# Eight conditioning calls in the scan's steps, and the norms' roots on quarter columns

**Trace summary.** The page is one execution under the profiler, slowest core; times in us unless marked ns, Lnnn a source line. Parts: engine busy times, 40 slices in busy tenths (PEclk is TensorE's granted clock), DMA queues, the critical chain, the costliest instruction groups (busy, mean ns, idle before and its releaser), DMA issues.

```text
span 3877.4 us, 79435 instructions
## 1 busy us (share of the span) xinstructions
PE 3638.0 (94%) x34172; PEld 3042.3 (78%) x34172; DVE 1930.2 (50%) x3404; ACT 1105.3 (29%) x2541; POOL 1173.6 (30%) x997
## 2 busy tenths in 40 slices
PE   6999999889899999999997999999899999999997
PEld 4778888777777888888885779888677778888885
DVE  3355556555565333333357355566455564444446
ACT  3454234344322111111114453242444231111112
POOL 1431100155205232323222331200354144434442
PEclk8999999899899999999998999999898999999998
DMA  4240000100100111111111220000100101111111
GB/s 186 88 168 33 29 23 12 55 4 4 62 22 33 35 42 34 41 36 40 38 48 55 88 110 12 23 23 23 40 4 4 66 33 55 43 50 47 43 54 55
DMA packets 30695, 180.47 MB, mean 47 GB/s; under 512 B 2624, under 2 KB 8256, under 8 KB 15168
## 3 DMA queue, kind: packets, MB, share of 16 engines
q1 hardware_dynamic: 29104, 173.53, 12.1%
q10 hardware_dynamic: 1296, 2.61, 0.2%
HBM read 167.74 MB, written 8.39 MB: 45 GB/s over the span
## 4 chain that ended last, share of the span: by engine, by line
PE 81%; DVE 9%; ACT 4%; issue 2%; POOL 1%; DMA 1%; PEld 1%; ACTq 0%; PEldq 0%; POOLq 0%; DVEq 0%; SPq 0%
PE ps L1506 39%; PE ps L866 10%; PE ps L876 7%; PE ps L899 4%; PE ps L1002 3%; PE ps L1044 2%; PE ps L1335 2%; PE ps L1344 1%; PE ps L1309 1%; PE ps L908 1%; PE ps L1372 1%; PE ps L1405 1%; PE ps L1087 1%; PE ps L1109 1%; DVE Yn L2547 1%
## 5 line engine op out<-in xcount | busy, mean ns | idle before, releaser
L1506 PE MATMUL ps<-Yn_parts,ring_parts 128*128 128x512 f32 (+1 forms) x3888 | 800.0, 367 | 2.2 <-DVE Yn_parts L2813 1.9
L1506 PEld LDWEIGHTS ps<-Yn_parts,ring_parts 128*128 128x128 f32 x3888 | 671.5, 189 | 129.1 <-DVE Yn_parts L2813 5.3
L1506 PE MATMUL ps<-temp_parts,ring_parts 128*128 128x512 f32 (+1 forms) x2560 | 732.2, 372 | 9.0 <-DVE Hn_parts L2760 4.9
L3120 POOL TENSOR_TENSOR ring_parts<-ring,consts 128x2048 fp32r<-128x2048 f32 x62 | 286.2, 4617 | 1094.5 <-DMA ring<-in_ff 1094.5
L1506 PEld LDWEIGHTS ps<-temp_parts,ring_parts 128*128 128x128 f32 x2560 | 464.2, 189 | 98.2 <-DVE Hn_parts L2760 7.0
L2707 DVE SCALAR_TENSOR_TENSOR Xn<-ps,mods,Xn 128x256 f32<-128x256 f32 (+1 forms) x364 | 251.8, 692 | 554.3 <-PE ps L1506 497.8
L866 PE MATMUL ps<-ring_parts,Xn_parts 128*128 128x256 f32 x2560 | 506.2, 293 | 22.0 <-DVE Hn_parts L2291 15.5
L1506 PE MATMUL ps<-Hn_parts,ring_parts 128*128 128x512 f32 (+1 forms) x1280 | 470.8, 368 | 0.0
L2094 ACT ACTIVATE Yn<-ps 128x256 f32<-128x256 f32 (+1 forms) x160 | 88.5, 553 | 1243.9 <-PE ps L1506 1243.9
L866 PEld LDWEIGHTS ps<-ring_parts,Xn_parts 128*128 128x128 f32 x2560 | 418.8, 196 | 26.0 <-issue 21.3
L866 PE MATMUL ps<-ring_parts,Hn_parts 128*128 128x256 f32 x1280 | 367.7, 287 | 0.0
(11 more groups left out here) (351 smaller groups left out, 5492.4 us busy)
## 6 DMA issues: line engine op xcount, KB each, us to landing
ring<-in_ff SPq DMA_DIRECT2D x64, 1024.0 KB, 4.8
ring<-in_ada SPq DMA_DIRECT2D x22, 2048.0 KB, 9.0
ring<-in_halves SPq DMA_DIRECT2D x26, 1024.0 KB, 4.8
Xn<-in_x SPq DMA_DIRECT2D x2, 2560.0 KB, 9.9
Hn<-in_ada SPq DMA_DIRECT2D x2, 2048.0 KB, 20.8
Xn<-in_x SPq DMA_DIRECT2D x2, 2048.0 KB, 20.7
kept_x<-Xn SPq DMA_DIRECT2D x4, 1024.0 KB, 4.4
Xn<-kept_x SPq DMA_DIRECT2D x2, 2048.0 KB, 9.8
```

The costliest lines, as they stand in the source:

```text
L1506: m = pe.matmul(ps[:, bank, 0:hi - lo], w[a][:, k, j * P:(j + 1) * P], x[b][:, k, lo:hi], start=(k == 0 and part == 0), stop=(k == k_n - 1 ...
L3120: link(TT(by(half_hi[s]), by(half[s]), spread(ones, 1, HALF // P), ALU.mult))
```

**Old kernel.**

| what | value |
|---|---|
| time, median of 3 runs | 3881.83 us (3877.06 to 3886.8) |
| profiled execution, its own time | 3879.24 us |
| its span in the profile | 3877.4 us |
| TensorE products (PE) | 3638.0 us busy, 94% |
| TensorE weight loads (PEld) | 3042.3 us, 78% |
| VectorE (DVE) | 1930.2 us, 50% |
| ScalarE (ACT) | 1105.3 us, 29% |
| GpSimd (POOL) | 1173.6 us, 30% |
| chain of work that ended last | PE 81%, DVE 9%, ACT 4%, issue 2% |
| DMA, mean over the span | 47 GB/s |

**Computes.**

```python
for layer in range(DEPTH):                       # DEPTH = 2
    sh1, sc1, g1, sh2, sc2, g2 = split(silu(c) @ ada_w[layer] + ada_b[layer], 6)
    # csh1 ... cg2: the same with c_ctx
    y, yc = token_mixers(x * (1 + sc1) + sh1, xc * (1 + csc1) + csh1, ...)
    x = layer_norm(ALPHA * x + g1 * (y @ w_out[layer]), ln1_g, ln1_b)
    x = layer_norm(ALPHA * x + g2 * squared_relu_mlp(x * (1 + sc2) + sh2, w_ff1, w_ff2), ln2_g, ln2_b)
    ...
```

**Change tried.** Four conditioning calls of each layer (vectors 2 to 5) are made in the scan: in each of steps 0 to 7 or so one chunk's rows, ScalarE's copy and half a turn, and every second step VectorE's addition. Layer 0 keeps two calls in latent attention, layer 1 none. The chunk lies in the half of `Xn` that the scan does not use, so x is loaded again after the calls. The rope product stays in the last step only. The variance of a segment is now laid on four groups of 32 partitions, a quarter of the columns each; root and reciprocal work on a quarter of the columns, and four products ("wide") spread the result again. The diff is cut to its core.

```diff
-ADA_WITH = [[(0, 2), (0, 3), (0, 4), (0, 5), (1, 0), (1, 1)], [(1, 2), (1, 3), (1, 4), (1, 5)]]
+ADA_WITH = [[(1, 0), (1, 1)], []]
+ADA_SCAN = (2, 3, 4, 5)
...
+        "group_row": a == 32 * np.arange(4)[None, :],
...
+            def on_step(what, s_):
+                return [(what, s_, 0, s_ - 1)] if 1 <= s_ <= 2 * len(ADA_SCAN) else []
+            def conds(s_):
+                return [("cond", s_, 0, c) for c in range(len(ADA_SCAN)) if s_ == 2 * c + 2]
...
-                plan += u(1) + late("off", 0) + late("off", 1) + soon("pk", 0)
+                plan += u(1) + on_step("keep", s_) + late("off", 0) + late("off", 1) + soon("pk", 0)
...
-                plan += u(4) + soon("pk", 1) + one("reach", s_, 1) + soon("atm", 1)
+                plan += [u(4)[0]] + on_step("turn", s_) + [u(4)[1]] + conds(s_) + soon("pk", 1) + one("reach", s_, 1) + soon("atm", 1)
...
-                plan += [("b", s_, 0, 0)] + soon("seed", 0) + soon("start", 1) + soon("mask", 1) + soon("seed", 1)
+                plan += [("b", s_, 0, 0)] + on_step("rows", s_ + 1) + soon("seed", 0) + soon("start", 1) + soon("mask", 1) + soon("seed", 1)
...
                 sp.wait_ge(sems["x_free"], L + 1)
                 load(mine[PREP_HALVES])
+                for j in range(2 * len(ADA_SCAN)):
+                    if j:
+                        sp.wait_ge(sems["ada_rows"], rows_before(L, j))
+                    sp.dma_start(Xn[:, 0:KT * CW], d["ada"][rows_before(L, j)]).then_inc(sems["ada_in"], 16)
+                sp.wait_ge(sems["ada_mm"], rows_before(L + 1, 0) // 2)
...
-                    if what == "seed" and s_ and q == 0:
+                    if what == "rows":
+                        pe.wait_ge(sems["ada_in"], 16 * (rows_before(L, lv + 1) - ADA_RING))
+                        for k in range(KT):
+                            g = 32 * (k % 4)
+                            for bank, at_col, c0, c1 in ((0, P, 0, CW - P), (1, P, CW - P, CW)):
+                                m = pe.matmul(ps[g:g + 32, bank, at_col:at_col + c1 - c0], silu_c[:, 2 * k:2 * k + 32], scan_chunk[:, k, c0:c1],
+                                              start=(k < 4), stop=(k >= 4), skip_group_check=True)
+                        m.then_inc(sems["ada_rows"], 1)
+                    if what == "turn":
+                        pe.wait_ge(sems["ada_kept"], rows_before(L, lv + 1))
+                        pe.wait_ge(sems["u_ysb1"], nth("u_ysb1", 4 * s_ + 4))
+                        for j in range(4):
+                            at_col = 2 * P + 2 * (4 * (lv % 2) + j)
+                            m = pe.matmul(ps[:, 3, at_col:at_col + 2], scan_kept[:, lv % 2, j * P:(j + 1) * P], cst["pick"],
+                                          start=True, stop=True, skip_group_check=True)
+                        if lv % 2:
+                            m.then_inc(sems["ada_mm"], 1)
+                    if what == "seed" and s_ == NT - 1 and q == 0:
                         pe.matmul(ps[:, 0, P:512], ident, rope_row[:, 0:512 - P], start=(q == 0), stop=True, skip_group_check=True)
...
                     if what == "b":
                         pe.wait_ge(sems["u_inv0"], nth("u_inv0", 2 * s_ + 1))
+                        if s_:
+                            pe.wait_ge(sems["ada_sum"], rows_before(L, min(2 * len(ADA_SCAN), s_ - s_ % 2)) // 2)
...
             def var_of(c, bank, of, lo, hi):
-                pe.matmul(ps[:, bank, 0:hi - lo], cst["quarter"].broadcast_to([P, P]), of[:, 0, lo:hi], start=True, stop=True).then_inc(sems["ln_var"], tally("ln_var"))
+                for n_, r in enumerate(blocks32):
+                    m = pe.matmul(ps[r, bank, 0:w_], cst["quarter"].broadcast_to([P, 32]), of[:, 0, lo + n_ * w_:lo + (n_ + 1) * w_],
+                                  start=True, stop=True, skip_group_check=True)
+                m.then_inc(sems["ln_var"], tally("ln_var"))
+            def wide_of(c, bank, of, lo, hi):
+                pe.wait_ge(sems["ln_inverse"], nth("ln_inverse", c + 1))
+                for n_ in range(4):
+                    m = pe.matmul(ps[:, bank, n_ * w_:(n_ + 1) * w_], cst["group_row"][:, n_:n_ + 1].broadcast_to([P, P]), of[:, 1, lo:lo + w_],
+                                  start=True, stop=True, skip_group_check=True)
+                m.then_inc(sems["ln_wide"], tally("ln_wide"))
...
+                    if what == "keep":
+                        act.wait_ge(sems["ada_rows"], rows_before(L, lv + 1))
+                        A(scan_kept[:, lv % 2, 0:CW - P], ps[:, 0, P:CW], ACT.Copy)
+                        A(scan_kept[:, lv % 2, CW - P:CW], ps[:, 1, P:2 * P], ACT.Copy).then_inc(sems["ada_kept"], 1)
...
-                    root_of(c, 4 + c, mix_eps, ps[:, 4 + c, 0:hi - lo])
+                    root_of(c, 4 + c, mix_eps, ps[:, 4 + c, 0:(hi - lo) // 4])
...
-                root = ps[:, bank, 0:w_]
                 dve.wait_ge(sems["ln_root"], nth("ln_root", c + 1))
-                link(dve.reciprocal(root, root))
+                dve.reciprocal(of[:, 1, lo:lo + w_], ps[:, bank, 0:w_]).then_inc(sems["ln_inverse"], tally("ln_inverse"))
-            def scale_of(bank, lo, hi):
+            def scale_of(c, bank, lo, hi):
+                dve.wait_ge(sems["ln_wide"], nth("ln_wide", c + 1))
...
+                    if what == "cond":
+                        ada(L, ADA_SCAN[lv], 3, 2 * P)
```

More of the change, by code:

```diff
@@ L42 @@
 SCAN_MASKS = LEVELS + 1
-ADA_WITH = [[(0, 2), (0, 3), (0, 4), (0, 5), (1, 0), (1, 1)], [(1, 2), (1, 3), (1, 4), (1, 5)]]
+ADA_WITH = [[(1, 0), (1, 1)], []]
+ADA_SCAN = (2, 3, 4, 5)
+ADA_RING = 4 + 2 * sum(len(calls) for calls in ADA_WITH)
 PREP_HALVES, OUT_HALVES = 11, 4
@@ L225 @@
     "phase", "chain_pe", "chain_act", "chain_dve", "chain_pool",
-    "chunk_in_0", "chunk_in_1", "last_in", "half_in_0", "half_in_1", "up_used", "down_used", "split", "h_high", "h_split", "hidden", "consts_in", "early_in", "x_in", "params_in", "weights_in", "qk_parts", "out_done",
+    "chunk_in_0", "chunk_in_1", "last_in", "half_in_0", "half_in_1", "up_used", "down_used", "split", "h_high", "h_split", "hidden", "consts_in", "early_in", "ada_in", "weights_in", "qk_parts", "out_done",
     "w_high", "w_split", "half_free", "x_free", "x_back", "x_part_0", "x_part_1", "x_part_2", "x_part_3", "ln_out", "o_split", "silu_ready", "ada_rows", "ada_kept", "ada_mm", "ada_sum", "h_lat",
-    "prod", "evac_act", "evac_dve", "relu", "sq_done", "ln_mean", "ln_centred", "ln_square", "ln_part", "ln_kept", "ln_var", "ln_root",
+    "prod", "evac_act", "evac_dve", "relu", "sq_done", "ln_mean", "ln_centred", "ln_square", "ln_part", "ln_kept", "ln_var", "ln_root", "ln_inverse", "ln_wide",
     "ln_sum", "ln_moved", "out_free", "ln_scaled", "fold", "h_seg", "x_seg",
@@ L233 @@
     "r_kz", "r_kv", "r_state", "r_stage", "r_o",
-    "g_tanh", "g_veps", "g_rstd", "g_y",
+    "g_tanh", "g_veps", "g_y",
     "c_y", "sel_in", "d_wide", "dn_ready", "d_sq", "d_sum", "d_root", "d_norm", "dn_gates",
@@ L252, in build @@
         cshape = {"ident": 128, "tri": 256, "upto": 256, "ones": 128, "rel": 256, "age": 256,
-                  "left": 2, "heads_diag": H, "pick": 2, "quarter": 1, "rope": NT * 128}
+                  "left": 2, "heads_diag": H, "pick": 2, "quarter": 1, "group_row": 4, "rope": NT * 128}
         consts = sb("consts", [P, sum(cshape.values())])
@@ L608, in latent_users, with rows_before @@
             return {of: (5 + i % 2, users[i - 2] if i >= 2 else None) for i, of in enumerate(users)}
+        scan_chunk = Xn[:, 0:KT * CW].rearrange("p (k n) -> p k n", k=KT)
+        scan_kept = Xn[:, KT * CW:KT * CW + 2 * CW].rearrange("p (a n) -> p a n", a=2)
+        assert KT * CW + 2 * CW <= KT // 2 * NTOK
+        def rows_before(L, j):
+            return ADA_RING + 2 * len(ADA_SCAN) * L + j
         def rows_ahead(L):
@@ L709, in x_saved @@
         def x_saved(n_):
-            return 32 if n_ in (1, 2) else 16
+            return 16 if n_ == 3 else 32
         def tokens(L):
@@ L795, in _ @@
                     if n_ == 3:
-                        sp.dma_start(X[:, :, 0:NCTX], d["x"][:, :, 0:NCTX]).then_inc(sems["x_in"], 16)
+                        sp.dma_start(X[:, :, 0:NCTX], d["x"][:, :, 0:NCTX]).then_inc(sems["x_part_0"], 16)
                 if L == 0:
@@ L1439, in var_of @@
             def var_of(c, bank, of, lo, hi):
+                w_ = (hi - lo) // 4
                 pe.wait_ge(sems["ln_kept"], nth("ln_kept", c + 1))
-                pe.matmul(ps[:, bank, 0:hi - lo], cst["quarter"].broadcast_to([P, P]), of[:, 0, lo:hi], start=True, stop=True).then_inc(sems["ln_var"], tally("ln_var"))
+                for n_, r in enumerate(blocks32):
[3 more added lines that the diff above has]
+            def wide_of(c, bank, of, lo, hi):
+                w_ = (hi - lo) // 4
+                pe.wait_ge(sems["ln_inverse"], nth("ln_inverse", c + 1))
[3 more added lines that the diff above has]
+                m.then_inc(sems["ln_wide"], tally("ln_wide"))
             def settle_mean(L, c):
```

(58 more changed lines are left out.)

**Effect.** New time over old: 1.0181, so slower.

The changed kernel takes 3948.94 us (median of 4 runs, 3941.72 to 3954.32) against 3879.44 us before: ratio 1.0181, 95% interval 1.0156 to 1.0206. It is slower by 70 us, where 20 us less was forecast. The profiled execution took 3954.32 us, with a span of 3952.4 us (before: 3877.4).

What follows compares the result with a forecast made beforehand. TensorE was taken to bound the kernel in latent attention and the scan. 3882 us less 50 freed in attention plus 30 in the scan, norms net nothing, gave 3862 us, range 3838 to 3886.

Steps and rivals of the forecast that it cites:

- A call that leaves latent attention: Latent attention: a call of two chunks frees 6.3 us of TensorE time, eight calls 50 us, nearly all on the path.
- The same work arrives in the scan: Scan: 50 us of rows and turns arrive, 36 without the rope product; idle time takes 11, copies and additions add 5: 30.
- the sum: Whole kernel: 3882 - 50 + 30 = 3862 us, with the norms at net nothing.
- the list of what arrives: Scan, 16 steps: each gets a chunk of rows (2.2 us) and half a turn (0.94), plus ScalarE's copies and VectorE's additions.
- Leaving out the rope product: Scan: the filler product with the rope table goes from 16 steps, 0.91 us each, saving 14.6 us in all.
- The norms come to nothing: Norms: reciprocals fall to about a quarter, mostly hidden; 4 us gained, about as much lost to widening products; net nothing.
- The strongest way to a slower end: Scan: no idle time absorbs work, steps wait 1.2 us more; scan grows 55 us, norms add 6: 3893 us (slower: 0.17).

**Why the prediction was wrong.**

The main cause: the 2 MB chunk loads that moved into the scan hold up TensorE's own code. The changed kernel took 3948.94 us; with seven of eight of a scan's loads cut to 128 KB, and every product kept, it took 3861.39 us. That is 88 us, more than the whole loss of 70. Eight bare loads in each scan of the kernel before, which nobody reads, made it 100 us slower.

The scan is unrolled code of small products: before the change TensorE's instructions came in blocks of 16 KB, one every 3.8 us. Behind a burst of 2 MB a block started as much as 10.2 us after the last one, and TensorE ran dry for 2.4 to 3.7 us, 13 times in the two scans. Each time it stood still at the end of a block: the gaps of a scan lie whole multiples of 256 TensorE instructions apart. Within 1.9 us of the end of each gap the granted clock fell from 1.00 (2.4 GHz) to 0.50 (1.2 GHz), for 7 to 31 us. The 13 gaps add up to 40 us, but shorter waits became fewer. Between the changed kernel and the one with small loads the two scans differ by 95 us in the profiled executions: 23 us is idle time and 72 us is products that took longer at the lower clock. The whole loss of these executions, 75 us, adds up from 94.8 us for the loads, 22.1 us by which the scans with small loads are longer than before, and 2.8 us elsewhere, less 44.7 us saved in attention.

In latent attention loads of the same size made no gap over 1.8 us. From 225 to 245 us of the kernel before, two chunks passed at 211 GB/s and TensorE was busy for all 20 us, with 179 product instructions; the scan has 1,613 in 50 us. Code blocks started 14.7 us apart there, and this is their queue in those 20 us:

```profile
q8 instruction: 2, 0.03, 0.7%
```

With every byte loaded into the scan in eight paced pieces a step, of smaller packets too, the kernel took 3891.11 us. The 30 us that stay above the small loads are not explained.

The Trainium skill, "Runtime: NRT & Kernel Launch", section "Instruction fetch mechanics", says that code comes in 16 KiB blocks over a DMA queue of the sequencer, and that the cost of crossing a block is mostly hidden. The block size agrees with the trace (56 to 59 packets, 0.92 to 0.97 MB a scan); that it is hidden holds in the kernel before, with no gap over 1.8 us, and not beside these loads.

The Trainium skill, "TensorE: Matmul & The Clock Gate", section "HAM oscillation — how this bites in real kernels", tells of a clock that falls behind each wait for a DMA, in a loop of loads and products. The trace agrees (1.00 ahead of the gap, 0.50 behind it), though here the wait is for code, not for data.

Point by point:

- *A call that leaves latent attention frees 6.3 us each, 50 us in all.* Right in kind; 44.7 us measured (23.0 and 21.7 for four calls each).
- *The same work arrives in the scan, less the rope product and what idle time takes up: 30 us.* The work was sized well. With the loads cut to a sixteenth the scans were 22.1 us longer than before (13.3 and 8.8), where 30 was forecast, and the kernel took 3861 us, where the sum had said 3862. That the totals lie 1 us apart is partly luck: against the kernel before timed beside it, that run was 14 us shorter by the medians and 8 by the ratio, not 20. What failed is the step before it: the list of what arrives held TensorE's work and two engines' copies and additions, and no term for 16 loads of 2 MB in a stage that ran at 4 GB/s with a DMA share of 0.02. The loads cost the scans 94.8 us.
- *Leaving out the rope product saves 14.6 us.* Wrong for the kernel before, where leaving it out alone cost 41 us, the clock of the scans falling from 0.93 and 0.92 to 0.81 and 0.78. The prediction never asked what a product that nobody reads was for. In the changed kernel this did no harm that was measured: with the product put back in its steps it took 3955.61 us.
- *The norms come to nothing.* Right as a sum: outside of attention and scan the profiled execution changed by 2.8 us; its two halves, 4 us gained and 4 lost, were not measured apart. The reciprocals shrank as forecast, from 3366 to 958 ns and from 1759 to 548, and the time did not follow. This is the view of their line after:

```profile
L2797 DVE RECIPROCAL Hn<-ps x6: 548/754/958, 2086.3 to 3939.2; 128x64 f32<-128x64 f32 x3, 128x128 f32<-128x128 f32 x3
```

- *The strongest way to a slower end is a chain that takes each addition in full, at 3893 us.* The side was right and the mechanism wrong: with the loads small, the scans grew by 22.1 us, less than the 30 of the sum and far from the 55 of this chain.

**What to carry to other kernels.**

A stage of many small unrolled products needs its own code stream: here 16 KB every 3.8 us, which came late beside a burst of data. Before moving loads into such a stage, look at the instruction queue's rows and count how long a burst would hold a block up; if the loads must go there, issue them in small pieces paced by the stage's progress, which took 58 of 88 us back here. A product whose result nobody reads may be what keeps the clock, so take it out by itself and measure before counting it as saved.

**What the runs showed of the hardware.**

- A code block of TensorE is one packet of 16 KB for 256 instructions (57 blocks for 14,883 instructions in one scan, and all gaps of a scan whole multiples of 256 instructions apart), about 1 us long, and TensorE went on 1.2 to 1.6 us after it had landed, in every gap over 1.8 us of every scan traced. The trace does not have the time at which a block was asked for, so where it waited (in its engine's ring or ahead of it) is not shown; that the burst delays it is.
- Where code blocks were 14.7 us apart (latent attention before), 2 MB loads left TensorE busy for 20 of 20 us at 211 GB/s; where they were 3.8 us apart, 13 gaps came for the 14 chunk loads that start inside the two scans.
- A gap of 2.74 us costs more behind it than itself: the clock was 0.50 for the next 12.5 us, in which PE was busy for 12.46.
- The clock fell without any such gap too. With the rope product left out of the kernel before, no gap reached 1.8 us and PE was busy for 443.8 of 494.5 us, yet the clock of the two scans was 0.81 and 0.78.
